# One encoder layer on one core: query, key and value tiles computed by seven half products instead of eight

**Trace summary.** The page is one execution under the profiler, slowest core; times in us unless marked ns, Lnnn a source line. Parts: engine busy times, 40 slices in busy tenths (PEclk is TensorE's granted clock), DMA queues, the critical chain, the costliest instruction groups (busy, mean ns, idle before and its releaser), DMA issues.

```text
span 2687.2 us, 37892 instructions
## 1 busy us (share of the span) xinstructions
PE 2659.4 (99%) x14024; PEld 2279.3 (85%) x14024; DVE 2021.4 (75%) x2301; ACT 1208.5 (45%) x1658; POOL 301.6 (11%) x221
## 2 busy tenths in 40 slices
PE   8999999999999999999999999999999999999998
PEld 7999888888888888878888888888888888888887
DVE  7888655555545457886999999999999888886534
ACT  7433333323324344553555555555555444444432
POOL 0000000000002440000122222222222000000000
PEclk9999999999999999999999999999999999999999
DMA  6443522222225796453434434444446755544323
GB/s 259 140 138 118 149 80 78 78 87 86 78 86 178 241 334 248 146 199 125 172 123 167 161 135 165 148 154 147 148 176 251 274 191 183 211 175 157 132 102 111
DMA packets 185371, 425.45 MB, mean 158 GB/s; under 512 B 18486, under 2 KB 52654, under 8 KB 182702
## 3 DMA queue, kind: packets, MB, share of 16 engines
q1 hardware_dynamic: 152704, 355.67, 37.7%
q10 hardware_dynamic: 32558, 68.28, 7.0%
HBM read 351.49 MB, written 72.41 MB: 158 GB/s over the span
## 4 chain that ended last, share of the span: by engine, by line
PE 84%; issue 12%; DVE 1%; ACT 1%; DMA 1%; POOL 1%; POOLq 0%; DVEq 0%; SPq 0%; ACTq 0%
PE bank L3045 20%; PE bank L3047 10%; PE bank L2614 7%; PE bank L2612 7%; PE bank L2613 7%; PE bank L2899 6%; PE bank L2901 6%; PE bank L2902 6%; PE bank L2851 3%; PE bank L2853 3%; PE bank L2852 3%; PE bank L2645 1%; PE bank L2964 0%; POOL m_sums L915 0%; DMA x_f<-xT 0%
## 5 line engine op out<-in xcount | busy, mean ns | idle before, releaser
L3045 PE MATMUL bank<-act_both,w_hi 128*128 128x512 f32 x1280 | 456.0, 399 | 0.0
L999 ACT CAST w_hi<-w_raw 128x1024 fp32r<-128x1024 f32 x178 | 180.5, 1050 | 452.2 <-PE bank L2614 255.2
L3047 PE MATMUL bank<-act_both,w_lo 128*128 128x256 f32 x1280 | 359.5, 281 | 0.0
L1649 DVE TENSOR_TENSOR w_lo<-w_raw,w_hi 128x1024 fp32r<-128x1024 f32 x176 | 215.4, 1256 | 133.5 <-ACT w_hi L999 131.9
L2612 PE MATMUL bank<-act_both,w_hi 128*128 128x512 f32 x752 | 296.2, 394 | 0.9 <-DVE w_lo L1649 0.9
L2613 PE MATMUL bank<-act_both,w_hi 128*128 128x512 f32 x752 | 293.1, 390 | 0.0
L2614 PE MATMUL bank<-act_both,w_lo 128*128 128x512 f32 x752 | 293.0, 390 | 0.0
L3045 PEld LDWEIGHTS bank<-act_both,w_hi 128*128 128x128 f32 x1280 | 240.5, 188 | 59.9
L3047 PEld LDWEIGHTS bank<-act_both,w_lo 128*128 128x128 f32 x1280 | 241.8, 189 | 0.0
L3045 PE MATMUL bank<-d,w_hi 128*128 128x512 f32 x640 | 229.9, 399 | 0.0
L2899 PE MATMUL bank<-w_hi,xop 128*128 128x512 f32 x560 | 218.1, 389 | 2.0 <-DVE acc L2442 1.1
(11 more groups left out here) (366 smaller groups left out, 6467.5 us busy)
## 6 DMA issues: line engine op xcount, KB each, us to landing
w_raw<-w_in SPq DMA_DIRECT2D x92, 512.0 KB, 4.2
w_a_even<-w_ffn_in SPq DMA_DIRECT2D x80, 512.0 KB, 5.1
xop<-xop_dram SPq DMA_DIRECT2D x35, 1024.0 KB, 9.9
w_a_odd<-w_ffn_in SPq DMA_DIRECT2D x60, 512.0 KB, 5.6
xop_dram<-h_sums ACTq DMA_DIRECT2D x20, 1024.0 KB, 5.9
o_a_odd<-w_ffn_pieces SPq DMA_DIRECT2D x40, 512.0 KB, 8.2
o_a_even<-w_ffn_pieces SPq DMA_DIRECT2D x39, 512.0 KB, 7.2
w_raw<-w_ffn_in SPq DMA_DIRECT2D x36, 512.0 KB, 5.8
```

The costliest lines, as they stand in the source:

```text
L999: nc.scalar.copy(w_hi[:, 2 * par + half], w_raw[:, half]).then_inc(hi_ready, 1)
L1649: nc.vector.tensor_tensor(w_lo[:, 2 * par + half], w_raw[:, half], w_hi[:, 2 * par + half].bitcast(F32), ALU.subtract).then_inc(lo_ready, 1)
L3045: nc.tensor.matmul(out.rearrange("p (a t) -> p a t", a=2), w_hi[:, slot, k], parts, start=j < 2 and k == 0, stop=False, skip_group_check=True)
L3047: last = nc.tensor.matmul(out[:, 0:S], w_lo[:, slot, k], parts[:, 0], start=False, stop=k == HALF - 1, skip_group_check=True)
```

**Timings so far.**

| | us |
|---|---|
| median of three runs | 2688.24 (2688.04 to 2689.61) |
| the profiled execution's own time | 2689.05 |
| its span in the profile | 2687.2 |
| TensorE matmul busy | 2659.4 (99%) |
| VectorE busy | 2021.4 (75%) |
| ScalarE busy | 1208.5 (45%) |
| 12 gate pairs, first to last matmul start | 57.3 to 302.2 |
| one head in the steady part | 428.08 to 481.03 |

**Reference program.**

```python
xn = rmsnorm(h, g_pre_mix)
proj = xn @ w_in                      # 2048 x 8704: 8+8+8 + 8+2+2 head tiles of 128, 16+16 gate tiles
qa, ka, va, qb, kb, vb, gate_a, gate_b = jnp.split(proj, offs, axis=-1)
qb = axial_rope(rmsnorm(qb.reshape(B, S, GQA_Q_HEADS, HEAD_DIM), g_q))
kb = axial_rope(rmsnorm(kb.reshape(B, S, GQA_KV_HEADS, HEAD_DIM), g_k))
ya = neighbourhood_attention(qa, ka, va, rpb) @ w_branch_a
yb = gqa_attention(qb, kb, vb) @ w_branch_b
mix = (jax.nn.sigmoid(gate_a) * ya + jax.nn.sigmoid(gate_b) * yb) @ w_out
```

**Modification.** All 36 query, key and value tiles are made by 18 seven-product pairs ahead of the attention, together with 2 gate pairs (20 pairs in all); the results are stored to device memory and each attention input is loaded back on the GpSimd queue when its buffer is free. The remaining 24 gate tiles are units ("fillers") woven between the attention steps: 3 before the first head, 2 in each of 8 heads, 2 at the change of key group, 3 at the end. The head loop is written out instead of being a loop. The first key tile is loaded and squared inside the last pair, and the two halves of the staging tile `gate_st` change places. Waits of later stages are renumbered, and the gains' semaphores are merged into one.

```diff
-HEAD_UNITS = 4
-GROUP_UNITS = 2 + PER_KV * HEAD_UNITS
 PRODUCTS = 7
 GATE_UNITS = 4
-GATE_PAIRS = KT - GATE_UNITS
+HEAD_PAIRS = HEADS * 2 + KV
+GATE_PAIRS = HEAD_PAIRS + 2
+FIRST_FILLER = GATE_UNITS // 2 + GATE_PAIRS - HEAD_PAIRS
+FILLERS = 2 * (KT - FIRST_FILLER)
 SKIP_GATES = PRODUCTS * GATE_PAIRS // 2
 N_ATT = GATE_UNITS + SKIP_GATES
-N_GATES = N_ATT + KV * GROUP_UNITS
-N_BRANCH = N_GATES + GATE_UNITS
+N_BRANCH = N_ATT + FILLERS
...
@@ -119,16 +124,42 @@
 def w_in_order():
 
     order = [first + m for m in (0, 1) for first in (T_GA, T_GB)]
-    order += [first + m for m in range(GATE_UNITS, KT) for first in (T_GA, T_GB)]
     for j in range(KV):
         order += [T_KB + j, T_VB + j]
         for h in range(j * PER_KV, (j + 1) * PER_KV):
             order += [T_QB + h, T_KA + h, T_QA + h, T_VA + h]
-    return order + [first + m for m in (2, 3) for first in (T_GA, T_GB)]
+    return order + [first + m for m in range(GATE_UNITS // 2, KT) for first in (T_GA, T_GB)]
...
+
+def head_pair(h):
+
+    return h // PER_KV + 1 + 2 * h
+
...
 ATT_TILES = 2 * (GATE_UNITS // 2 + GATE_PAIRS)
-END_TILES = ATT_TILES + KV * GROUP_UNITS
+STORES = GATE_UNITS * 8 + 8 * GATE_PAIRS
+
+
+START_UNITS, MID_UNITS, END_UNITS = 3, 2, FILLERS - 2 * HEADS - 5
+
+
+def head_unit(h, i):
+
+    return N_ATT + START_UNITS + 2 * h + i + (MID_UNITS if h >= PER_KV else 0)
+
+
+MID = N_ATT + START_UNITS + 2 * PER_KV
+END = N_BRANCH - END_UNITS
...
 
-            with pool.Fori(1, NORM_FFN_IN) as q:
-                root(q)
+            def load(dst, p, which, done):
+                pool.dma_start(dst[:], att_dram.ap()[p, which]).then_inc(done, 16)
+
+            def load_qb(h):
+                pool.wait_ge(rope_c_ready, norm_of(h - 1) + 1)
+                load(qb_raw, head_pair(h), 0, qb_landed)
+
+            pool.wait_ge(lo_ready, GATE_PAIRS * PRODUCTS + H_GATES + 2)
+            load(kb_raw, group_pair(0), 0, qb_landed)
+            load(qa_raw, head_pair(0) + 1, 0, qa_landed)
+            pool.wait_ge(gate_stored[1], STORES)
+            pool.wait_ge(qb_landed, 16)
+            load(qb_raw, head_pair(0), 0, qb_landed)
+            pool.wait_ge(pair_out, GATE_PAIRS)
+            load(ka_raw, head_pair(0), 1, ka_landed)
+            pool.wait_ge(x_lo_ready, KT + HALF)
...
+            for h in range(HEADS):
+                if h == PER_KV - 1:
+                    pool.wait_ge(va_landed, 16 * (h + 2))
+                    load(vb_raw, group_pair(1), 1, va_landed)
+                if h + 1 < HEADS:
+                    pool.wait_ge(na_lo_ready, 2 * h + 1)
+                    load(ka_raw, head_pair(h + 1), 1, ka_landed)
+                    pool.wait_ge(na_lo_ready, 2 * h + 2)
+                    load(qa_raw, head_pair(h + 1) + 1, 0, qa_landed)
+                    root(norm_of(h + 1) + 1 - (1 if h == PER_KV - 1 else 0))
+                    if h == PER_KV - 1:
+                        pool.wait_ge(va_landed, 16 * (h + 3))
+                    pool.wait_ge(va_turned, h + 1)
+                    load(va_raw, head_pair(h + 1) + 1, 1, va_landed)
+                    if h == PER_KV - 1:
+                        root(norm_of(h + 1) + 1)
+                    if h + 2 == PER_KV:
+                        pool.wait_ge(qb_landed, 16 * (PER_KV + 1))
+                        load(kb_raw, group_pair(1), 0, qb_landed)
+                        pool.wait_ge(qb_landed, 16 * (PER_KV + 2))
+                    if h + 2 < HEADS:
+                        load_qb(h + 2)
+
 
             def root_t(which, t0, t1, count):
                 pool.wait_ge(nat_var, count)
@@ -1082,8 +1156,17 @@
 
             def store_pair(p, slot):
                 act.wait_ge(pair_out, p + 1)
-                act.dma_start(gate_dram.ap()[p + GATE_UNITS].rearrange("g p t -> p g t"), gate_st[:, slot]).then_inc(
-                    gate_stored[slot], 16)
+                rows = att_dram.ap()[p] if p < HEAD_PAIRS else gate_dram.ap()[p - HEAD_PAIRS + GATE_UNITS // 2]
+                act.dma_start(rows.rearrange("g p t -> p g t"), gate_st[:, slot]).then_inc(gate_stored[slot], 16)
...
+                    if p == GATE_PAIRS - 1 and j == 5:
+                        act.wait_ge(gate_stored[1], STORES)
+                        head_norm_inputs(0, 1, kb_raw)
...
+            for h in range(HEADS):
...
+                exps(neg_top_b, h + 1, scores, 0, rs, exp_b)
+                if h:
+                    filler_hi(f0 - 1)
+                if h + 1 < HEADS:
+                    if h == PER_KV - 1:
+                        head_norm_inputs(e + 1, 1, kb_raw)
+                    else:
+                        head_norm_inputs(e + 1, 0, qb_raw)
+                evacuate_pT(turned_b, h + 1, pT_hi_b)
+                filler_hi(f0)
+                exps(neg_top_a, h + 1, na_scores, 1, None, exp_a)
+                if h + 1 < HEADS and h != PER_KV - 1:
+                    rope_high(e + 1, q_hi)
...
+            for h in range(HEADS):
...
+                if h and h != PER_KV:
+                    keep_head_b(h - 1)
+                    turned_values(h - 1)
+                top_of_b(h)
+                if h and h != PER_KV:
+                    low_pT(pT_hi_a, h - 1, pT_lo_a)
+                    na_lows(h)
+                if h:
+                    filler_lo(f0 - 1)
+                normalise(exp_b, h + 1, 0, inv_b, probs_b)
+                if h + 1 < HEADS:
+                    if h == PER_KV - 1:
+                        low_part(e + 1, 1, kb_raw)
+                    else:
+                        low_part(e + 1, 0, qb_raw)
+                if h:
+                    keep_head_a(h - 1)
+                top_of_a(h)
+                low_pT(pT_hi_b, h, pT_lo_b)
+                filler_lo(f0)
+                if h + 1 < HEADS:
+                    if h == PER_KV - 1:
+                        mean_square(e + 2, DH, B_NORM)
+                        rope(e + 1, 1, kb_raw, (e + 2, 2))
...
+                    else:
+                        mean_square(e + 2, 1, B_NORM)
+                        rope(e + 1, 0, qb_raw)
+                        normalise(exp_a, h + 1, 1, inv_a, probs_a)
+                        rope_low(e + 1, q_lo, q_hi)
...
+            def filler(n, hooks=None):
...
+            pe.wait_ge(first_kept, GATE_PAIRS)
+            second_half_first(N_ATT, 0, {12: start_group})
+            filler(N_ATT + 1, {4: lambda: spread(1, B_NORM)})
+            turn_group_values(0)
+            pe.wait_ge(rope_done, 1)
+            sum_and_rotate(1)
+            filler(N_ATT + 2)
+            for h in range(HEADS):
+                e = norm_of(h)
+                pe.wait_ge(rope_lo_ready, e + 1)
+                if h:
+                    pe.wait_ge(biased_a, TT * h)
+                score((q_hi, q_lo), (k_hi, k_lo), score_b)
+                filler(head_unit(h, 0))
+                if h:
+                    values_a(h - 1)
+                pe.wait_ge(probs_b, h * TT + TT)
+                turn_probs(turned_b)
+                pe.wait_ge(na_lo_ready, h * 2 + 2)
+                score((qa_hi, qa_lo), (ka_hi, ka_lo), score_a)
+                if h + 1 < HEADS:
+                    pe.wait_ge(head_a_read, h)
+                    sum_and_rotate(e + 1)
+                filler(head_unit(h, 1))
+                if h + 1 < HEADS:
+                    pe.wait_ge(rope_s_ready, e + 2)
+                if h == PER_KV - 1:
+                    spread(2, B_NORM)
+                values_b(h)
+                pe.wait_ge(probs_a, h * TT + TT)
+                turn_probs(turned_a)
+                if h + 1 < HEADS:
+                    pe.wait_ge(norm_var, e + 3)
+                if h != PER_KV - 1:
+                    own_values(h)
                 else:
...
+                    filler(MID)
+                    pe.wait_ge(pT_lo_a, h * 2 + 2)
+                    turn_group_values(1)
+                    own_values(h)
+                    pe.wait_ge(rope_done, e + 2)
+                    pe.wait_ge(head_b_read, h + 1)
+                    sum_and_rotate(e + 2)
+                    filler(MID + 1)
+            filler(END, {HALF: lambda: values_a(HEADS - 1)})
+            for n in range(END + 1, N_BRANCH):
+                filler(n)
```

More of the change, by code:

```diff
@@ L103, in plain, with va_bank @@
     return n - SKIP_GATES if n >= N_ATT else n
+def va_bank(h):
+    return B_PT + 1 if h == PER_KV - 1 else B_NORM
 def mix_block(n, idx):
@@ L477, in build @@
         p_lo_ready = sem("p_lo_ready")
-        gain_landed = [sem(f"gain_landed{i}") for i in range(4)]
+        gain_landed = sem("gain_landed")
+        qb_landed = sem("qb_landed")
+        ka_landed = sem("ka_landed")
+        qa_landed = sem("qa_landed")
+        va_landed = sem("va_landed")
         four_landed = [[sem(f"{name}_landed{par}") for name in ("a11", "a12", "a21", "a22")] for par in range(2)]
@@ L634, in _ @@
                                      table_landed, 16)
[L635 to L645, removed]
+            for u in range(3, FILLERS):
```

(234 more changed lines are left out.)

163 lines of the change are left out of this document (55 added, 108 removed).

**After the run.** The edit saved 0.53% of the run time.

The changed kernel took 2674.36 us (median of 4 runs, 2673.16 to 2675.61) against 2688.51 us (4 runs, 2688.04 to 2689.61): ratio 0.9947, 95% interval 0.9935 to 0.9959, or 14.1 us less. The profiled execution took 2674.86 us, its span is 2673.1 us.

What follows compares the result with a forecast made beforehand. TensorE was taken to bound both changed stages: 2688.2 us before, minus 13.3 for eight pairs replacing sixteen units, plus 3 for new waits, gives about 2678 us, range 2672 to 2690.

Steps and rivals of the forecast that it cites:

- The sum of the matmuls: TensorE, pairs and attention: eight pairs at 20.16 us come, sixteen units at 10.91 us go, -13.3 us in all.
- the gain is well below an eighth: Gate pairs: the seven-product scheme saves less than the eighth it looks like, because its matmuls are half as wide.
- The allowance of about 3 us for new waits: Attention: about 3 us lost in all where the first head starts and the key group changes.
- two units a head are enough to hide the softmax: Steady heads: the softmax fits inside one unit's 10.9 us, so two units instead of four leave them nearly free of waits.
- The head's period: Each attention head: its period should fall from 52.95 to about 31.1 us with two units instead of four.
- VectorE's work in it: Each attention head: VectorE loses two units' weights and evictions, 6.1 us, and keeps about 21.6 us, which fits.

**Why the prediction was right.**

The forecast was 2678 us, with 2672 to 2690 as the range, and a faster kernel; measured were 2674.36 us. The cause of the outcome is that eight seven-product pairs took the place of sixteen plain units on TensorE, which hardly waits: after the change TensorE is busy for 341.70 of the 341.72 us of the attention and for all of the 385.85 us of nineteen pairs.

- The sum of the matmuls was right: eight pairs at 20.16 us come and sixteen units at 10.91 us go, 161.3 - 174.6 = -13.3 us. The pairs' stretch grew by 161.65 us and the attention's shrank by 176.15. Running eight of the pairs' matmuls twice lengthened their stretch by 161.3 us, running sixteen units twice moved the end of the attention by 174.3 us, and those two kernels differ by 13.9 us on one chip. The new order of the attention gave about 1.4 us more: TensorE lost about 1.7 us to two waits at the start of the first head in the kernel before, and loses 0.3 us in the first unit of the attention now.
- That the gain is well below an eighth, because the matmuls are half as wide, was right. Sixteen units cost 174.6 us, and an eighth of that would be 21.8. A 256-column matmul costs 0.120 us and a 512-column one 0.227, so 0.0064 us are lost on each of the 8 x 168 new ones: 8.6 us, which is the gap. With two of the three matmuls of each step merged into a wide one (its half with the low activations is left out of the results) the twenty pairs became 14.4 us shorter at the same VectorE work, about 13 ns for each of the 1120 matmuls saved. Whether that cost is the matmul's own or that of the weights loaded for it stays open, because each matmul here has its own load and the merge removed both. The Trainium skill, page "TensorE: Matmul & The Clock Gate", section "Wait — 56ns, not 53.3ns?", gives a matmul a fixed part of 2.5 ns beside its columns at 2.4 GHz. This case agrees on a fixed part, but not on its size: with a granted clock of 1.00 and new weights for every matmul, 2 x 0.120 - 0.2273 leaves 12.7 ns.
- The allowance of about 3 us for new waits where the first head starts and where the key group changes was the mis-sized term: 0.3 us was lost at the start of the attention and nothing at the change of group, and about 1.7 us of old waits went, which the forecast had not counted. That is why the forecast was 3.6 us too high. With the first key tile's squaring put back behind the last store and the staging halves as they were, the kernel took 2674.90 us and its trace shows 0.7 us more of waiting, so that part of the change did little.
- That two units a head are enough to hide the softmax was right: in a steady head the probabilities are ready 3.8 and 3.3 us before TensorE takes them. With the heads' units cut to half their steps the kernel took 2620.03 us (one run) and a head 24.27 us, with TensorE waiting 20.0 us in all for probabilities, so the limit exists but lies 7 us a head lower.
- The head's period (forecast 31.1, measured 31.10) and VectorE's work in it (forecast 21.6, measured 21.43) came from subtracting two units from what a head took before, and both held.

What stays open is small: the start before the first pair is 1.1 us shorter and the stretches behind the attention 1.5 us longer in the two profiled executions. No run was made for that, and the four times of the changed kernel spread over 2.5 us.

**What to carry to other kernels.**

Where one engine is busy all the time, price a change by the distance between two starts of its instructions, in the shape that they will have: a scheme that saves an eighth of the products saves less when it halves the width of each. Then look for the next limit behind it, by the time from when a result is ready to when the busy engine takes it; work may be taken out of a head until that margin is gone.

**What the runs showed of the hardware.**

A load of 256 KB issued by GpSimd landed after 2.9 to 3.3 us (median 3.0) for the eight query tiles of the GQA branch, while the stretches of the steady heads show the DMA at 0.35 to 0.37. The Trainium skill, page "DMA: Bandwidth & Descriptors", section "Anatomy of one DMA — SWDGE (gpsimd) path", fits 2.0 us plus the bytes at 436 KB per us, an estimate of 2.6 us for this size; these loads are 0.3 to 0.7 us above it. Around the start of the attention the same size took longer, 6.5 us for the first value tile, among the reads of the bias table. There VectorE waited, and the query of the first head has a smaller margin than those of the others, by VectorE's timeline after:

```profile
487.10 3.70 DVE L1790 TENSOR_TENSOR bias<-bias_back,mask_t 128x512 f32<-128x512 f32 x6 [3.57 <-DMA bias_back<-pad_dram]
...
497.44 0.69 DVE L2045 TENSOR_TENSOR q_lo<-rope_c,q_hi 128x512 fp32r<-128x512 f32 x1
```

The table came 3.57 us after VectorE was free for it, and the first query was ready at 498.13, 1.8 us before the first score (499.97). I had looked for trouble in the heads' chains and not in a table that the kernel before read 41 us into its attention and the new one 24 us into its own. Tighter still is the first unit of the attention, where TensorE lost its 0.3 us: the low part of the first key is ready there at 471.88, 0.3 us before the rotation that waits for it starts (472.17).
